# Projections of a prefix block one slot earlier in a pipelined RWKV-7 and convolution layer on eight cores

### What is the reference?

```python
h = rmsnorm(x, pre_g); p = h @ w_in
ps = token_shift(p[..., :N_SHIFT], mu_shift)          # p + (previous row of p - p) * mu
r, k, v, z_r, wd, ad = ...                            # columns of ps
decay = exp(-exp(-softplus(-(w0 + tanh(wd) @ w_up)) - 0.5)); a = sigmoid(a0 + ad @ a_up)
kk = normalised per head(k * k_k); k = k * (1 + (a - 1) * k_a)
# over all 4096 rows, for each of 8 heads:
state = state * w_t + (state @ -kk_t) (kk_t * a_t)^T + v_t k_t^T;  y_t = state @ r_t
y_rwkv = (group_norm(y) + bonus) * silu(z_r)
u, gt, z_c = p[..., N_SHIFT:]
y_conv = silu(layer_norm(depthwise_conv31(u * sigmoid(gt)))) * silu(z_c)
x = x + rmsnorm(concat(y_rwkv, y_conv) @ w_out, post_g)
```

### What does the change do?

The units of block m move from slots 2m-2 and 2m-1 to slots 2m-3 and 2m-2, and with them the high and low halves, the squares, the scales and the `rs` products. Slot -1 now holds the five first units of block 1 beside the scales of tile 0, slot 0 the four last ones, and so on; slot 28 holds the last units of block 15, and slot 29 none. The output products stay in slots 30 to 33. The steps of the convolution's layer norm move one slot ahead as well (CONV), which keeps them in the same kind of slot, and the taps of the convolution that follow the units before slot 0 are three a unit in slots -3 and -2, and one a unit in slot -1.

```diff
@@ -577,7 +577,7 @@
 
 RATES = ("w0", "a0", "k_k", "k_a")
 
-CONV = 12
+CONV = 11
 TAPS_EARLY = 3
 
 FILL_SHARES = (10, 10, 10, 10, 10, 10, 10, 10, 10, 10, 10, 10)
@@ -608,7 +608,7 @@
              ("x00", c), ("x01", c), ("kk", e),
              ("q2", i), ("s0", c), ("u2", i), ("y1", c), ("o0", own_c), ("q4", i), ("x10", c), ("x11", c), ("u4", i), ("q8", i),
              ("s1", c and s < tiles), ("o1", own_c), ("mean", s == CONV + 1), ("var", s == CONV + 7), ("ar0", own_i), ("yT", own_y), ("u8", i), ("ar1", own_i), ("q16", i), ("vT", i),
-             ("rs", s % 2 and 0 <= (s + 3) // 2 < tiles // 2), ("bonus", own_i), ("u16", i), ("q32", i), ("d32", i)]
+             ("rs", s % 2 == 0 and 0 <= (s + 4) // 2 < tiles // 2), ("bonus", own_i), ("u16", i), ("q32", i), ("d32", i)]
     return [name for name, there in steps if there]
 
 
@@ -783,10 +783,10 @@
 
     def units_in(s):
 
-        m = (s + 2) // 2
+        m = (s + 3) // 2
         if not 0 <= m < blocks:
             return []
-        return [(m, o) for o in (range(0, NP + 1) if s % 2 == 0 else range(NP + 1, NU))]
+        return [(m, o) for o in (range(0, NP + 1) if s % 2 else range(NP + 1, NU))]
 
     def steps_due(s, point):
         return math.ceil(len(units_in(s)) * 3 * KB * sum(FILL_SHARES[:point + 1]) / sum(FILL_SHARES) - 1e-9)
@@ -1038,8 +1038,8 @@
                 square_out(u - 1)
                 out_std(u - 1)
             hook(4)
-            m = (s + 4) // 2
-            if s % 2 == 0 and 1 <= m < blocks:
+            m = (s + 5) // 2
+            if s % 2 and 1 <= m < blocks:
                 act.wait_ge(x_loaded, 16 * (m + 1))
                 if m >= 2:
 
@@ -1073,7 +1073,7 @@
                 ring.drained(last, ("vT", s))
             if ("rs", s) in ring.at:
                 ring.wait_filled(act, ("rs", s))
-                ring.drained(act.activation(rsb[:, (s + 3) // 2 % 2], ring[("rs", s)][:, 0:RB], ACT.Copy), ("rs", s))
+                ring.drained(act.activation(rsb[:, (s + 4) // 2 % 2], ring[("rs", s)][:, 0:RB], ACT.Copy), ("rs", s))
             hook(9)
             if 0 <= s + 2 < tiles:
                 lora_tanh(s + 2)
@@ -1095,12 +1095,12 @@
                 if c > first_own:
                     act.wait_ge(sq_summed, c - first_own)
                 act.activation(osq[:], O[:, c % 2], ACT.Square).then_inc(osq_ready, 1)
-            if s % 2 == 0 and s > first_slot and 0 <= m < blocks:
+            if s % 2 and 1 <= m < blocks:
                 squares(m)
 
         act.wait_ge(c_loaded, 16 * n_consts)
         for s in slots:
-            if s == first_slot + 2:
+            if s == first_slot + 1:
                 act.wait_ge(setup, 2)
             slot(s)
         for u in range(OWN_TILES - 2, OWN_TILES):
@@ -1350,7 +1350,7 @@
             g = m * NU + o
             v.wait_ge(pj_filled, g + 1)
             if o == 0:
-                ring.wait_drained(v, ("rs", 2 * m - 3))
+                ring.wait_drained(v, ("rs", 2 * m - 4))
             if g >= 2:
                 v.wait_ge(mixed, g - 1)
             v.tensor_tensor(raw[:, g % 2], pj[g % 2], rsb[:, m % 2], MUL).then_inc(raw_ready, 1)
@@ -1359,7 +1359,7 @@
 
             v.wait_ge(ss_ready, 2 * m + 2)
             if m >= 1:
-                ring.wait_filled(v, ("rs", 2 * m - 5))
+                ring.wait_filled(v, ("rs", 2 * m - 6))
             n = ch.mark(v.tensor_scalar(ss[:, 0], ss[:, 0], 1.0 / D, RMS_EPS, MUL, ADD))
             yield
             ch.wait(n)
@@ -1474,13 +1474,13 @@
             chunked = lambda a: a.rearrange("p a (c t) -> p a c t", c=2)
 
             u = s - 2 - first_own
-            steps = scales((s + 3) // 2) if ("rs", s) in ring.at and s > first_slot + 1 else own_steps(u) if 0 <= u < OWN_TILES else iter(())
+            steps = scales((s + 4) // 2) if ("rs", s) in ring.at and s > first_slot else own_steps(u) if 0 <= u < OWN_TILES else iter(())
 
             def hook(point):
                 for m, unit in units_due(s, point):
                     raw_unit(m, unit)
                     if s < 0:
-                        conv_taps(TAPS_EARLY)
+                        conv_taps(TAPS_EARLY if s < -1 else 1)
 
             def tick():
 
@@ -2007,7 +2007,7 @@
                     last = pe.transpose(ring.pairs(("vT", s))[:, p], vv[:, p], cst("ident"))
                 ring.filled(last, ("vT", s))
             if ("rs", s) in ring.at:
-                m = (s + 3) // 2
+                m = (s + 4) // 2
                 pe.wait_ge(rs_ready, 2 * m + 2)
                 ring.before_fill(pe, ("rs", s))
                 for j in range(2):
@@ -2029,12 +2029,12 @@
 
 
         pe.wait_ge(first.own_mixed, len(OWN_SHIFTED) - 1)
-        for s in slots[:3]:
+        for s in slots[:2]:
             slot(s)
         pe.wait_ge(first.own_mixed, len(OWN_SHIFTED))
         pe.wait_ge(setup, 3)
         pe.wait_ge(zeroed, 1)
-        for s in slots[3:]:
+        for s in slots[2:]:
             slot(s)
 
     return sync, scalar, gpsimd, vector, tensor
```

### What does the profiler show before the change?

One profiled execution on the slowest core, in us unless ns is written; L12 is line 12 of the kernel. 1 busy time (PEld: TensorE's weight loads), 2 busy tenths in 40 slices (PEclk: granted clock), 3 DMA queues, 4 the chain that ended last, 5 costly groups with the idle time before them and its releaser, 6 DMA issues.

```text
span 1322.5 us, 68619 instructions; the slowest of 8 cores (1305.4 to 1322.5 us)
## 1 busy us (share of the span) xinstructions
PE 1210.3 (92%) x30884; PEld 1072.1 (81%) x30884; DVE 881.8 (67%) x1982; ACT 719.2 (54%) x1685; POOL 601.3 (45%) x880
## 2 busy tenths in 40 slices
PE   4999959999999999999999998989999998987897
PEld 3988958898888888888888888888888888986563
DVE  4899766777676767676667665676766666654552
ACT  4334246666656666656566655667656564543431
POOL 2444276364536463636354645454545353442121
PEclk9999979999999999999999999999999998998899
DMA  6424310111111110101010101010102021015000
GB/s 190 164 102 139 119 64 13 58 36 36 36 36 36 36 41 31 68 4 68 4 68 4 68 4 67 4 67 4 67 4 99 4 67 35 4 41 203 3 33 33
DMA packets 18611, 71.36 MB, mean 54 GB/s; under 512 B 1936, under 2 KB 2064, under 8 KB 16272
## 3 DMA queue, kind: packets, MB, share of 16 engines
q1 hardware_dynamic: 18320, 66.97, 14.8%
HBM read 61.72 MB, written 5.24 MB: 51 GB/s over the span
## 4 chain that ended last, share of the span: by engine, by line
PE 65%; DVE 16%; ACT 8%; issue 6%; POOL 2%; DMA 1%; DVEq 0%; SPq 0%; ACTq 0%; POOLq 0%
PE b_acc L1682 25%; PE b_banks L1805 6%; PE b_banks L1789 5%; PE b_banks L1820 5%; PE b_banks L545 4%; DVE b_X_V L1546 4%; PE b_banks L1867 2%; DVE b_conv L486 2%; PE b_acc L1732 2%; PE b_banks L1891 2%; PE b_acc L1720 2%; ACT b_xT L865 2%; PE b_banks L1905 2%; PE b_banks L1833 1%; PE b_banks L2007 1%
## 5 line engine op out<-in xcount | busy, mean ns | idle before, releaser
L1682 PE MATMUL b_acc<-b_x_hi,b_w_hi 128*128 128x256 f32 x1152 | 338.1, 294 | 0.7 <-issue 0.7
L1682 PE MATMUL b_acc<-b_x_hi,b_w_lo 128*128 128x256 f32 x1152 | 337.6, 294 | 0.0
L1682 PE MATMUL b_acc<-b_x_lo,b_w_hi 128*128 128x256 f32 x1152 | 336.1, 294 | 0.0
L900 ACT ACTIVATE b_keep<-b_raw,b_mu 128x256 f32<-128x256 f32 x144 | 73.2, 508 | 290.7 <-DVE b_raw L1356 289.5
L1682 PEld LDWEIGHTS b_acc<-b_x_hi,b_w_hi 128*128 128x128 f32 x1152 | 221.0, 192 | 6.4 <-issue 1.0
L1682 PEld LDWEIGHTS b_acc<-b_x_hi,b_w_lo 128*128 128x128 f32 x1152 | 220.5, 191 | 4.9 <-issue 0.5
L1682 PEld LDWEIGHTS b_acc<-b_x_lo,b_w_hi 128*128 128x128 f32 x1152 | 219.9, 192 | 4.9 <-issue 0.3
L1131 POOL COPY b_carry<-b_raw 128x1 f32<-128x1 f32 x144 | 37.1, 257 | 283.9 <-ACT b_raw L901 283.4
L1202 POOL TENSOR_TENSOR b_k_mod<-b_k_mod,b_mix 128x512 f32<-128x512 f32 x32 | 40.8, 1276 | 181.5 <-DVE b_log_W L1523 178.0
L1356 DVE TENSOR_TENSOR b_raw<-b_acc,b_rs 128x256 f32<-128x256 f32 x144 | 60.2, 418 | 84.5 <-PE b_acc L1682 80.1
L1805 PEld LDWEIGHTS b_banks<-b_U,b_L_T 32*32 32x32 f32 x8192 | 82.1, 106 | 33.1 <-issue 10.0
(11 more groups left out here) (223 smaller groups left out, 2908.5 us busy)
## 6 DMA issues: line engine op xcount, KB each, us to landing
b_xT<-in_xT_seen SPq DMA_DIRECT2D x16, 1024.0 KB, 4.9
b_xT<-in_x_seen SPq DMA_DIRECT2D x15, 1024.0 KB, 5.3
a_w<-in_w_units SPq DMA_DIRECT2D x20, 512.0 KB, 4.9
b_mix<-in_w_prefix SPq DMA_DIRECT2D x8, 576.0 KB, 5.3
b_ow<-in_w_out SPq DMA_DIRECT2D x4, 1024.0 KB, 12.4
a_xT<-in_xT_own SPq DMA_DIRECT2D x4, 544.0 KB, 8.3
own_mix<-a_mix SPq DMA_DIRECT2D x8, 256.0 KB, 2.2
b_x_own<-in_x_own SPq DMA_DIRECT2D x1, 2048.0 KB, 19.4
```

Of the source, the lines that this page charges most:

```text
L900: act.activation(keep[:, g % 2], raw[:, g % 2], ACT.Copy, scale=mq[:, o:o + 1])
L1682: last = pe.matmul(pj[g % 2], w[:, kb, cs], x[:, m % 2, kb], start=kb == 0 and n == first_term, stop=kb == KB - 1 and n == last_term)
```

### How long did it take before?

| what | value |
|---|---|
| median of 3 runs | 1324.9 us (1321.17 to 1351.1) |
| the profiled execution | 1324.3 us, span 1322.5 us (slowest core; cores 1305.4 to 1322.5) |
| PE busy | 1210.3 us, 92% |
| DVE busy | 881.8 us, 67% |
| ACT busy | 719.2 us, 54% |
| POOL busy | 601.3 us, 45% |
| chain that ended last | PE 65%, DVE 16%, ACT 8%, issue 6%, POOL 2%, DMA 1% |
| granted TensorE clock, mean by core | 0.968 to 0.978 |

### What happened to the run time?

The kernel now needs 1.7% more time.

The changed kernel takes 1349.43 us in the median of 4 runs (1343.21 to 1355.31), the kernel before 1325.7. The ratio is 1.0167, with a 95% interval of 1.0117 to 1.0216: about 22 us slower. Forecast was 1325 us, between 1312 and 1339. In some executions, whatever the kernel, the cores of one die show a lower granted clock and take some per cent longer; the ratios leave these out, and where the profiled execution was touched, the four cores of the other die are compared.

The account below looks back on a forecast made before the run. TensorE was taken to bound the middle of the kernel, with projections filling its waits. The terms, 8 us lost in the run-in less 3 in slot 0 and 5 in slot 29, summed to about zero: 1325 us, between 1312 and 1339.

Parts of the forecast that it names:

- 8 us lost in the run-in: Before slot 0: a slot of four units comes in between, so slot 0 starts about 8 us later.
- the run-in's fixed series: End of slot -2, after the change -3: low halves on GpSimd 6.68 us, load of x 5.10, squares 2.19.
- the four passes: Inserted run-in slot: most matmuls run during the series, leaving four passes of taking, keeping and mixing, some 10 us.
- The 3 us back in slot 0: Slot 0: four units instead of five, one unit about 3.4 us, so about 3 of the 8 come back.
- Slots 1 to 28: Middle of the kernel: these slots only exchange parity; no gain or loss was put on them.
- The 4 to 5 us back in slot 29: Slot 29, 38.0 us: without its 12 groups of projection matmuls, about 0.4 us a group is given back.
- The output weights: End of the kernel: they load in slot 29 instead of 30, which costs or gives one or two us.
- The way to the slow side: Slot 29 keeps 38 us at a lower clock, run-in grows about 20: 1345 us, past 1352 if loads meet its chain.

### Why was the prediction wrong?

The forecast was no change: 8 us lost in the run-in, 3 given back in slot 0, and 5 in slot 29, which had lost its units. The measured ratio is 1.0167 (1.0117 to 1.0216), about 22 us. Two parts of the sum failed. The run-in, put at a net 5 us, cost 18: the inserted slot took 16.9 and not 10, and the 3 us of slot 0 did not come back. And the 5 us of slot 29 never came: it was no shorter without its units, and another 7 us longer with the output weights loading in it, net 4.6 at the end. The 18, less 0.5 for slot 29 itself, and the 4.6 make up the 22. Times of a slot are taken from its mark, ScalarE's squares of the keys near its start, as medians of the eight cores.

**The main cause.** The change takes four units of projection out of slot 29, which gets no shorter by it, and puts a slot of four units into the run-in before slot 0, where all that it takes is added. In the changed kernel the mark of slot -1 comes at 199.5 us instead of 182.6, and the delay is 18.2 us at slot 1 and 17.9 at slot 29. With only the run-in moved, and the end left as before, slot 1 started 19.0 us late as well. Nothing on the far side pays for it: with the loads of the end kept where they had been, slot 29 without units took 38.4 us, where it had taken 38.9 with them in the kernel before.

**The cost of the inserted slot.** Between the run-in's fixed series (low halves on GpSimd, load of x, squares) and the scales of tile 0 there is now a slot of four units. The prediction put 10 us on the four passes of it that are left behind the series. It took 16.9. What it had not counted is that VectorE makes the scales of a block in this slot, with taps of the convolution between their steps, and that the program gives TensorE the products of these scales (`rs`) before the last unit: TensorE waited 3.02 us for them, and then ran that unit at 1.2 GHz, in 5.4 us. With the twelve taps taken out of the slot the mark came at 191.3, 8.2 us sooner, and the unit took 3.0 us; what was then left, 8.7 us, is close to the 10. This is the term that was mis-sized most. The prediction had also counted on the next slot, with fewer taps and no block scales, being 2 us shorter; it took 27.0 us against 25.6.

**The 3 us back in slot 0.** One unit fewer should have given them. The slot took 29.1 us in the kernel before, with 28.7 to 29.7 on single cores, all granted a clock of 1.00. In the changed kernel it took 27.7 in the median, but by core from 26.0 to 33.0, with a mean of 28.9: 26.0 to 27.0 on the four cores that were granted 0.95 or 0.96, and 31.7 to 33.0 on the three that were granted 0.67 to 0.70. So 2 to 3 us came back where the clock held, and more than that was lost where it fell; on the mean nothing is left of them. Slot 0 of the core shown of the kernel before (1), then of that of the changed kernel (2):

```profile
209.60:238.40 28.80, 28.29 (x855) 25.78 (x854) 18.16 (x45) 21.39 (x51) 19.72 (x31) 1.00 0.14 43
```

```profile
227.40:255.90 28.50, 28.32 (x821) 25.74 (x820) 15.97 (x45) 17.15 (x45) 11.30 (x19) 0.83 0.09 35
```

TensorE counts as busy throughout in both, with fewer matmuls in the second, and is no faster.

**Slots 1 to 28.** They were said to exchange parity only. This held: 18.2 us late at slot 1, 17.9 at slot 29.

**The 4 to 5 us back in slot 29.** Read from groups of eight matmuls on the chain, 1.13 us each, of which 0.4 were thought to be more than the wait for VectorE that they cover. This step failed. With the loads held back, the empty slot took 38.4 us against 38.9. An empty slot in the middle of the kernel (13, in a kernel with only the run-in half of the change) took 30.3 against 30.4. And with the four units issued a second time in slot 29, only to occupy TensorE, it took 36.9. The sum had left the matmuls that stay at their old speed, and they did not keep it: slot 29 was granted 0.82 without the units and 1.00 with them, slot 13 0.54 and 0.95. In slot 13 the stretch with the level steps did get 2.0 us shorter without the units, 19.4 instead of 21.4. But the stretch behind them, from the low-rank product to the next mark, took 5.7 instead of 3.8, with the low-rank product at 2.01 us instead of 1.09. So gain and loss cancel in the traces. What an empty slot would take at the higher clock was not measured, as no run has both; the run with the units issued again shows only that they repay their own cost and 1.5 us more.

**The output weights.** Loading them in slot 29 was put at one or two us either way. They made the slot 45.6 us long, 7.2 more than with the loads held until slot 30, and 3.5 of that came back after slot 30, net 4.6 from slot 29 to the end. In the chain of slot 29 TensorE stands still in the midst of its matmuls (on the slowest core at 1180 us and at 1187), and runs at the lower clock for more of the slot: it was granted 0.69, where it was 0.82 with the loads held.

```profile
1180.49 0.10 PE b_banks L1768
1180.59 1.46 issue
1182.05 0.37 PE b_banks L1768
...
1187.32 0.79 issue
...
1209.18 2.01 PE b_banks L1891 x16
```

The last line is the low-rank product that opens the next slot, 2.01 us; in slot 29's trace of the kernel before it took 1.09. Stops of this kind, over 0.3 us each, add up to 5.3 us a core against 1.0 with the loads held, so some 4 of the 7.2 us are the standing still; the rest was not separated. All 22 stops of over 0.6 us end 1.3 to 1.6 us after a packet of a DMA queue that the page calls instruction has landed. Most likely TensorE waits for instructions there, as the loads fill the DMA engines, but no run shows this alone.

**The way to the slow side.** The prediction named it: slot 29 keeps its 38 us while the run-in grows by a whole slot, 1345 us. This is what happened, with the loads on top. The trace of before had a warning: from its low-rank product to its first output product slot 30 took 22.3 us, with the loads and no unit in that stretch, where slot 29, with a group of a unit and no loads, took 17.9 for the same steps. It shows both causes at once, the loads and the lower clock, and not how much each had.

**On the clock.** The Trainium skill, page "TensorE: Matmul & The Clock Gate", section "Part 1: The HAM clock gate", says that "the default state is throttled, and activity releases the throttle". The traces agree: an empty slot 29 without the loads was granted 0.82, with four more units 1.00. The slot without units in the middle of the kernel goes furthest: 0.54 over 30.1 us, although the small matmuls left in it count 24.95 us as busy. What this cost it is hidden by what the missing units saved.

**What holds together.** With the twelve taps out of the inserted slot and the loads held until slot 30, the kernel was at 1.0095 (1.0049 to 1.0140) of the kernel before instead of 1.0167. What is left at slot -1's mark is 11.0 us there, and 8.7 in the run with only the taps out. In the trace of the latter it is two units run one after the other behind ScalarE's squares, 3.07 and 2.82 us, with the `rs` products between them, and the take, the copies and ScalarE's rates behind. A version in which ScalarE takes the squares later, so that these units can run beside the load of x, was not tried, so this last part is read from the chain and not shown by a run.

### What carries over to other kernels?

Removing work that fills the waits of a serial chain can give back nothing, here also because TensorE was granted a lower clock without it (0.82 and 0.54 for 1.00 and 0.95) and the small matmuls that stayed took longer. Before booking a gain, ask how long the slot is without the work, and at which clock. Moving a pipeline stage ahead by a slot adds that slot to the run-in at its latency and not at its matmul time, and the moved stage also carries other things with it (here a release of buffers, which starts some 20 us of loads beside the busiest chain). In a run-in, side work on an engine that forms the scales is on the path of everything behind them.

### What did the runs show of the hardware?

- The small matmuls that are left without units did not keep the clock: in slot 13 without units TensorE counted as busy for 24.95 of 30.1 us and was granted 0.54; with its four units it was granted 0.95.
- The same 24 matmuls of a unit took 3.0 us, from first start to last end, when TensorE had been kept going, and 5.4 us when it had stood for 3.02 us just before.
- With the output weights arriving in slot 29 (92% DMA share in its first half, 363 GB/s), TensorE stopped for 1.46 and 0.79 us in the midst of a group, with no wait that the profile shows. With the loads held it did so too, but less (1.0 us a core in the slot instead of 5.3). Each stop of over 0.6 us ends 1.3 to 1.6 us after a packet of the DMA queue of the kind instruction (q8) has landed.

```profile
1169.50:1189.00 19.50, 12.81 (x392) 11.49 (x392) 10.87 (x27) 9.39 (x25) 4.06 (x5) 0.74 0.92 363
```
